# Roots through logarithm and exponential, masks added by VectorE, four turned tiles and four split slots in a two-block fp32 transformer kernel

## The chip, the cores and the metric

The kernel runs on one core of one Trainium2 chip. The metric is device time of one execution in microseconds; the median of several runs is compared. The input is one sequence of 512 positions with 1024 features.

## The reference, cut to what matters

Two transformer blocks follow each other. The first has a recurrent branch, a window attention and a feed-forward part; the second has two layers, one with two attention forms side by side and one with differential attention. Cut to what the change touches:

```python
def _rmsnorm(t, g):                      # also layer_norm: (y-mean)*rsqrt(var+eps)
    return t * lax.rsqrt(jnp.mean(t*t, -1, keepdims=True) + eps) * g

# block 1: 16 query heads, 4 key heads, window of 128 in blocks of 128
q = rope(rmsnorm(q)); k = rope(rmsnorm(k))            # norm per head of 64
s = where(valid, q @ k.T / 8, -inf)                   # 128 queries x 256 keys
m = max(max(s), sink); e = exp(s - m)
o = e / (sum(e) + exp(sink - m)) @ v
x = x + merge(recurrent, o) @ w_out
x = x + square(relu(rmsnorm(x) @ w_up)) @ w_down
x = x + (p @ w_p) * sigmoid(rmsnorm(x) @ w_gate)
# block 2, layer 0: 8 heads with a fixed mask of three dilated windows (the mixture),
# and 8 latent heads
cq = rms_norm(h_q); qb = cq @ w_q_up; qb = concat(qb[:64], rope(qb[64:96]))
ckv = rms_norm(h_kv); kv = ckv @ w_kv_up
x = layer_norm(ALPHA * x + concat(mixture, softmax(qb @ kb.T) @ vb) @ w_out)
x = layer_norm(ALPHA * x + conv_ffn(x))
x = x + sigmoid(x @ w_gate) * (p @ w_p)
# layer 1: the same with 8 heads of (softmax(q1 k1) - lam * softmax(q2 k2)) @ v,
# and an RMS norm of every head's output
```

All of it is fp32. The weights are read once, 195 MB in 359 pieces.

## The kernel before, in words

**Tiles.** Activations lie transposed, 128 features by 512 positions to a tile. Every product is made as three fp32r matmuls: an operand is split into a rounded part (`hi`) and the rest (`lo`), and hi·hi, lo·hi and hi·lo go into one PSUM bank (L1226, L1227, L1228 in the helper `product`). The split of an activation is one ACT instruction for `hi` (L1426) and one subtraction for `lo`, on DVE (L1609, L1841) or POOL (L1942).

**Weights.** A piece of weights is eight 128x128 tiles. SP loads it into one of three raw slots, ACT rounds it (L1401), POOL subtracts (L1915), and the split pair lies in a split slot until TensorE has used it. There are three split slots `w_hi`/`w_lo`; the tile `mask_hi`/`mask_lo` has room for two more (`EXTRA_A`, `EXTRA_B`), which the plan switches on and off (`slot_on`, `slot_off`), since that tile also holds the window band, the mixture masks and a third turned tile (`ptx`). So there are four slots at the start, five from the window attention to the first embedding product (`embed(0)`), three until the latents, four in the latents, five in the following norm and feed-forward part, four in the second embedding and the differential attention, and five to the end.

**The order.** `make_plan()` writes one list of steps; `weave()` interleaves streams (weight products of the next head, scores and softmax of this one, values of the one before) by given shares. Each engine walks the same list and does its part of each step, so an instruction stands behind everything that the list has put before it on its engine.

**Attention.** A score step makes 128 queries by 512 keys in one of the banks 2 to 4 (L1346 or the helper's three lines). DVE takes the negative maximum (L1780), ACT the exponential with its sum (L1523), DVE the reciprocal and the scaling (L1786, L1789). A *turn* (L1232, four transposes through TensorE with the identity) puts 128 keys by 512 queries into bank 5 or 6, ACT and DVE split it into a `pt` pair, and the *pv* step multiplies it with the head's values into bank 7 (`times_values`, L694). In the mixture two `pt` pairs exist, and a turn and a pv alternate; the latents and the differential attention have a third pair in half of the mask tile.

**Masks.** The window attention adds a band by one more matmul per head and block, identity times band (L1307, 64 of them). The mixture adds its mask by two more per score step, identity times `mask_hi` and `mask_lo` (L1334, L1335, 32 of each); the mask tile is filled after the first embedding product, by four loads, four ACT roundings (L1519) and four POOL subtractions (L1964).

**Roots.** A norm's sums come out of TensorE in a bank. ACT takes the square root (L1434, layer norm L1546), DVE the reciprocal (L1622, L1829), a copy spreads the few values over 512 columns (L1627, L1831), TensorE turns the result into place. Square root and exponential lie in different tables of ACT, and a table load stands in front of each when the other was used before. `warm_root` puts the load of the root's table ahead of a layer norm.

**Latent heads.** For each head a product gives the query, which DVE multiplies by the spread root (L1809), multiplies the rotated half by the sine (L1811), and POOL multiplies the other by the cosine and adds them (L1969, L1971). ACT then rounds the 96 rows (L1426 `qk_hi` 96x512).

## Time and profile before

| what | value |
|---|---|
| median of 3 runs | 2630.08 us (2626.74 to 2632.47) |
| profiled execution, own time | 2629.4 us |
| its span | 2628.1 us |
| mean granted TensorE clock | 0.959 of full |
| PE / DVE / ACT / POOL busy | 94% / 42% / 41% / 43% |
| matmuls, weight loads | 10820 each |
| longest chain, share of the span | PE 71%, DVE 11%, ACT 8%, POOL 6%, issue 3% |

The profile's times are those of one execution, microseconds from the span's start. The busy share of TensorE contains time in which it ran at the lower of its two clock levels (granted clock 0.50), so a stage is read from its windows: length, PE busy, and granted clock together. A matmul of 128x512 starts 0.23 us after the one before when nothing is waited for and the clock is full. A number in square brackets in a row is the idle time of that engine before the instruction, and what ended it.

### The profile page before, as it was taken

How to read it: one execution, taken by the hardware profiler on the slowest of the kernel's cores; microseconds unless marked ns; L12 is line 12 of the kernel's file. 1: busy time of each engine (PE TensorE's matmuls, PEld its weight loads, DVE VectorE, ACT ScalarE, POOL GpSimd, SP SyncE). 2: the span in 40 equal slices, each digit the busy share in tenths (PEclk: the TensorE clock that was granted, in tenths of full speed). 3: DMA queues.
4: the chain of work that ended last, by engine and by line, in shares of the span. 5: the costliest groups of instructions: out<-in, count | busy, mean ns of one | idle time of the engine just before them, and what ended most of it. 6: DMA issues, size and time to landing. Idle time of an engine off the chain costs nothing.

```text
span 2628.1 us, 28273 instructions
## 1 busy us (share of the span) xinstructions
PE 2458.3 (94%) x10820; PEld 1957.3 (74%) x10820; DVE 1112.4 (42%) x1795; ACT 1066.9 (41%) x1705; POOL 1138.3 (43%) x570
## 2 busy tenths in 40 slices
PE   5989998999999998998778999999899998999999
PEld 4667776877888876676566888888667776888887
DVE  4656467331222134554563413125477744312134
ACT  3453347533223334344442523234455644423233
POOL 5322455564444445333434444444544424444452
PEclk8999998999999999998888999999999998999999
DMA  3101222322223222111002233322211112323331
GB/s 130 41 25 49 81 80 72 102 96 86 94 92 112 97 87 65 41 48 38 32 17 72 81 104 98 98 96 65 90 57 57 50 55 66 103 96 97 99 96 62
DMA packets 57013, 198.95 MB, mean 76 GB/s; under 512 B 6448, under 2 KB 6832, under 8 KB 56880
## 3 DMA queue, kind: packets, MB, share of 16 engines
q1 hardware_dynamic: 55584, 194.87, 23.2%
q10 hardware_dynamic: 1296, 2.27, 0.2%
q8 instruction: 87, 1.43, 0.2%
q14 instruction: 46, 0.38, 0.0%
HBM read 195.02 MB, written 2.10 MB: 75 GB/s over the span
## 4 chain that ended last, share of the span: by engine, by line
PE 71%; DVE 11%; ACT 8%; POOL 6%; issue 3%; DMA 1%; DVEq 0%; POOLq 0%; ACTq 0%; SPq 0%
PE bank L1226 21%; PE bank L1227 21%; PE bank L1228 21%; PE bank L1232 2%; POOL w_lo L1915 1%; DVE t_tiles L1774 1%; POOL t_tiles L1975 1%; DVE stats_sb L1780 1%; ACT w_hi L1401 1%; ACT t_tiles L1523 1%; DVE pt_lo L1609 1%; PE bank L1369 1%; DMA m_tiles<-in_p 1%; PE bank L1279 1%; ACT qk_hi L1426 1%
## 5 line engine op out<-in xcount | busy, mean ns | idle before, releaser
L1915 POOL TENSOR_TENSOR w_lo<-w_raw,w_hi 128x1024 fp32r<-128x1024 f32 x238 | 572.6, 2407 | 775.5 <-ACT w_hi L1401 747.7
L1915 POOL TENSOR_TENSOR mask_lo<-w_raw,mask_hi 128x1024 fp32r<-128x1024 f32 x121 | 292.8, 2421 | 325.6 <-ACT mask_hi L1401 314.7
L1226 PE MATMUL bank<-a_hi,w_hi 128*128 128x512 f32 x996 | 403.7, 405 | 19.3 <-POOL a_lo L1942 13.8
L1228 PE MATMUL bank<-a_hi,w_lo 128*128 128x512 f32 x996 | 394.4, 396 | 0.0
L1227 PE MATMUL bank<-a_lo,w_hi 128*128 128x512 f32 x996 | 394.2, 396 | 0.0
L1226 PE MATMUL bank<-h_hi,w_hi 128*128 128x512 f32 x864 | 348.0, 403 | 10.3 <-issue 5.1
L1227 PE MATMUL bank<-h_lo,w_hi 128*128 128x512 f32 x864 | 338.8, 392 | 0.0
L1228 PE MATMUL bank<-h_hi,w_lo 128*128 128x512 f32 x864 | 338.6, 392 | 0.0
L1401 ACT ACTIVATE w_hi<-w_raw 128x1024 fp32r<-128x1024 f32 x226 | 237.1, 1051 | 219.6 <-PE bank L1228 182.3
L1226 PEld LDWEIGHTS bank<-a_hi,w_hi 128*128 128x128 f32 x996 | 191.3, 192 | 62.4 <-issue 23.2
L1228 PEld LDWEIGHTS bank<-a_hi,w_lo 128*128 128x128 f32 x996 | 190.7, 191 | 41.8
L1227 PEld LDWEIGHTS bank<-a_lo,w_hi 128*128 128x128 f32 x996 | 191.5, 192 | 38.6 <-issue 1.2
L1763 DVE SCALAR_TENSOR_TENSOR x_resid<-x_resid,bank 128x512 f32<-128x512 f32 x104 | 71.0, 684 | 329.1 <-PE bank L1228 329.1
L1226 PE MATMUL bank<-a_hi,mask_hi 128*128 128x512 f32 x516 | 205.3, 398 | 0.7 <-DVE a_lo L1841 0.7
L1226 PEld LDWEIGHTS bank<-h_hi,w_hi 128*128 128x128 f32 x864 | 163.9, 190 | 56.0 <-issue 22.9
L1228 PE MATMUL bank<-a_hi,mask_lo 128*128 128x512 f32 x516 | 202.4, 392 | 0.0
L1227 PE MATMUL bank<-a_lo,mask_hi 128*128 128x512 f32 x516 | 202.3, 392 | 0.0
L1227 PEld LDWEIGHTS bank<-h_lo,w_hi 128*128 128x128 f32 x864 | 164.0, 190 | 35.4 <-issue 2.9
L1228 PEld LDWEIGHTS bank<-h_hi,w_lo 128*128 128x128 f32 x864 | 163.6, 189 | 34.8
L1226 PE MATMUL bank<-h_hi,mask_hi 128*128 128x512 f32 x432 | 171.1, 396 | 4.5 <-DVE h_lo L1609 3.4
L1228 PE MATMUL bank<-h_hi,mask_lo 128*128 128x512 f32 x432 | 168.7, 390 | 0.0
L1227 PE MATMUL bank<-h_lo,mask_hi 128*128 128x512 f32 x432 | 168.7, 390 | 0.0
(314 smaller groups left out, 3926.4 us busy)
## 6 DMA issues: line engine op xcount, KB each, us to landing
w_raw<-in_weights SPq DMA_DIRECT2D x359, 512.0 KB, 3.5
x_resid<-in_x ACTq DMA_DIRECT2D x8, 256.0 KB, 9.5
out<-x_resid SPq DMA_DIRECT2D x8, 256.0 KB, 2.1
m_tiles<-in_p SPq DMA_DIRECT2D x6, 256.0 KB, 3.0
t_tiles<-in_mask SPq DMA_DIRECT2D x4, 256.0 KB, 3.2
mats<-in_mats SPq DMA_DIRECT2D x1, 320.0 KB, 8.5
cos_sb<-in_rope SPq DMA_DIRECT2D x1, 256.0 KB, 9.2
sin_sb<-in_rope SPq DMA_DIRECT2D x1, 256.0 KB, 9.7
```

The lines of the kernel that those rows point to most:

```text
L1226: pe.matmul(out, w_parts[0], x_parts[0], start=start, stop=False)
L1227: pe.matmul(out, w_parts[0], x_parts[1], start=False, stop=False)
L1228: return pe.matmul(out, w_parts[1], x_parts[0], start=False, stop=stop)
L1232: done = pe.transpose(out[:, i * P:(i + 1) * P], tile, ident)
L1279: done = pe.matmul(bank[:, tt * s.n:(tt + 1) * s.n], ap(part)[:, tt * P:(tt + 1) * P], cols, start=i == 0, stop=i == len(s.buf) - 1)
L1369: done = pe.matmul(var[:, at + tt:at + tt + 1], tile[:, tt * P:(tt + 1) * P], ones[:, 0:1], start=start and tt == 0, stop=stop and tt == 3)
L1401: act.activation(hi, raw[:, x % RAW_SLOTS, :], ACT.Copy).then_inc(*up("w_rounded_act", "w_hi", x))
L1426: act.activation(pair(s.buf)[0][rows], ap(s.tmp)[rows], ACT.Copy).then_inc(*up("act_rounded", "hi", op, i))
L1523: act.activation(ap(s.buf), bank, ACT.Exp, bias=st[:, 0:1], accum_out=st[:, 1:2]).then_inc(*up("act_value", "exp", *s.key))
L1609: dve.tensor_tensor(lo[rows], ap(s.tmp)[rows], f32(hi[rows]), ALU.subtract).then_inc(*up("dve_rest", "lo", op, i))
L1763: dve.scalar_tensor_tensor(x_sb[:, n, :], x_sb[:, n, :], s.arg, bank, ALU.mult, ALU.add).then_inc(*up("dve_value", "x", stage, n))
L1915: pool.tensor_tensor(lo, raw[:, x % RAW_SLOTS, :], f32(hi), ALU.subtract).then_inc(*signal("w_rest", "w_lo", x))
```

## The change

1. The inverse root becomes exp(−½·ln(value)) on ACT, from one table with the softmax's exponential; the table is loaded at marked places (`logs`). DVE makes one Newton step with two small instructions and the spread, which now multiplies two broadcast inputs. The factor of the latent query's norm moves into the logarithm's scale.
2. The window's band is no longer a matmul: a DVE instruction per head (`tensor_tensor_reduce`) reads the bank and the band, writes the negative sum to SBUF and gives the minimum; the exponential reads SBUF. The bank is free after this instruction instead of after the exponential.
3. The mixture's masks likewise: one such instruction in place of the negative maximum, in place of two matmuls. The mask lies as one fp32 tile of 896 columns, from which each score step takes a shifted part, loaded early by two transfers; the split masks go.
4. There are four split slots throughout, and no extra slots.
5. In the latent heads the spread root is multiplied by cosine and sine once; per head remain one multiplication and one 32-row addition on DVE, and nothing on POOL but the splits. The query's split comes after the key's in the list.
6. `times_values` makes four turns first and then four pv steps, with four pairs (three `pt` and one borrowed); the shares in `weave()` change with it.

```diff
-RAW_SLOTS, SPLIT_SLOTS = 3, 3
-EXTRA_A, EXTRA_B = SPLIT_SLOTS, SPLIT_SLOTS + 1
+RAW_SLOTS, SPLIT_SLOTS = 3, 4
+NO_MAXIMUM = float(2 ** 120)
...
# times_values
-        behind, moved = len(room) - 1, []
-        for ct in range(4 + behind):
+        moved = []
+        for ct in range(8):
...
-            if ct >= behind:
-                c = ct - behind
+            else:
+                c = ct - 4
...
# list of the latent heads (qkv_latent)
-        p.add("q_up", hh, n=hh, bank=got[0], buf=m[0], tmp=m[1],
-              before=p.take(m[0], ("hi", "lat_q", hh), ("lo", "lat_q", hh)), before_tmp=p.take(m[1], ("q_rot", hh)))
-        p.split("lat_q", hh, q_dst, m[0], (("q_rot", hh),), free, rows=slice(0, B_DIM))
+        p.add("q_up", hh, n=hh, bank=got[0], buf=m[hh % 2], before=p.take(m[hh % 2], ("hi", "lat_q", hh), ("lo", "lat_q", hh)))
...
+        p.split("lat_q", hh, q_dst, m[hh % 2], (("q_rot", hh),), free, rows=slice(0, B_DIM))
...
-        weave((part, steps), (softmax, 4), (values, 8 if slot == n_ab + 2 else 5, 0.12))
+        weave((part, steps), (softmax, 4), (values, 12 if slot == n_ab + 2 else 8, 0.05))
...
# TensorE: window scores, mixture scores
-                    pe.matmul(out, q_lo[rows, cols], k_hi[rows, keys], start=False, stop=False)
-                    done = pe.matmul(out, ident_r[:, :], band_r[:, 2 * P - width:2 * P], start=False, stop=True)
+                    done = pe.matmul(out, q_lo[rows, cols], k_hi[rows, keys], start=False, stop=True)
...
-                if mask:
-                    q.wait_ge(("mask_hi", 3), ("mask_lo", 3))
-                    pe.matmul(bank, ident_r[:, :], mask_hi[:, qt, :], start=False, stop=False)
-                    done = pe.matmul(bank, ident_r[:, :], mask_lo[:, qt, :], start=False, stop=True)
...
# ACT: root
-                act.activation(inv, bank[:, 0:4 * s.n], ACT.Sqrt, bias=eps_col(eps), scale=scale).then_inc(*up("act_value", "root", *s.key))
+                act.activation(log, bank[:, 0:4 * s.n], ACT.Ln, bias=eps_col(eps * over), scale=scale * over).then_inc(*up("act_value", "log", *s.key))
+                q.wait_ge(("log", *s.key))
+                act.activation(inv, log, ACT.Exp, scale=-0.5).then_inc(*up("act_value", "inverse", *s.key))
...
# DVE: root, window scores, mixture scores, latent query
+                dve.scalar_tensor_tensor(tmp, bank[:, 0:4 * s.n], eps / scale, inv, ALU.add, ALU.mult).then_inc(*up("dve_value", "newton", *s.key))
+                q.wait_ge(("newton", *s.key))
+                dve.scalar_tensor_tensor(tmp, tmp, -0.5 * scale * over, inv, ALU.mult, ALU.mult).then_inc(*up("dve_value", "newton_step", *s.key))
+                q.wait_ge(("newton_step", *s.key))
+                spread(ap(s.tmp), tmp, inv, 4 * s.n).then_inc(*up("dve_spread", "spread", *s.key))
...
-                dve.tensor_reduce(nm, bank.rearrange("p (h c) -> p h c", h=2)[:, :, 0:width], AX.X, ALU.max, negate=True
-                                  ).then_inc(*up("dve_value", "nmax1", *s.key))
+                for u in range(2):
+                    at = slice(u * 2 * P, u * 2 * P + width)
+                    dve.tensor_tensor_reduce(ap(s.buf)[:, at], bank[:, at], band[:, 2 * P - width:2 * P], -1.0, NO_MAXIMUM, ALU.add, ALU.min,
+                                             nm[:, u:u + 1]).then_inc(*up("dve_value", "nmax1", *s.key, u))
...
+            elif s.kind == "scores" and s.arg[3]:
+                at = 3 * P - s.n * P
+                q.wait_ge(("scores", *s.key), ("load", "mask", 1), *s.before)
+                dve.tensor_tensor_reduce(ap(s.buf), bank, mask[:, at:at + S], -1.0, NO_MAXIMUM, ALU.add, ALU.min, stat(s.i)[:, 0:1]
+                                         ).then_inc(*up("dve_value", "masked", *s.key))
...
+                dve.tensor_tensor(rstd[PE_ROWS], rstd[PE_ROWS], cos_t[PE_ROWS], ALU.mult).then_inc(*up("dve_value", "root_cos"))
+                dve.tensor_tensor(rstd[ROT_ROWS], rstd[ROT_ROWS], sin_t[ROT_ROWS], ALU.mult).then_inc(*up("dve_value", "root_table"))
...
-                dve.tensor_tensor(ap(s.tmp)[PE_ROWS], ap(s.buf)[ROT_ROWS], sin_t[ROT_ROWS], ALU.mult).then_inc(*up("dve_value", "q_sin", hh))
+                dve.tensor_tensor(ap(s.buf)[PE_ROWS], ap(s.buf)[PE_ROWS], ap(s.buf)[ROT_ROWS], ALU.add).then_inc(*up("dve_value", "q_rot", hh))
...
# POOL: latent query, masks
-                pool.tensor_tensor(raw_q, raw_q, cos_t[PE_ROWS], ALU.mult).then_inc(*signal("pool_value", "q_cos", hh))
-                q.wait_ge(("q_cos", hh), ("q_sin", hh))
-                pool.tensor_tensor(raw_q, raw_q, ap(s.tmp)[PE_ROWS], ALU.add).then_inc(*signal("pool_value", "q_rot", hh))
```

How the order moves, first on ACT, in one latent head. Before (`pt_hi` rounds a turned tile, `qk_hi` 96x512 is the query, 64x512 the key, L1523 the exponential):

```order
L1426 ACTIVATE pt_hi<-bank6 128x512
L1426 ACTIVATE qk_hi<-m_tiles 96x512
L1523 ACTIVATE t_tiles,stats_sb<-bank2,stats_sb 128x512
L1426 ACTIVATE pt_hi<-bank5 128x512
L1426 ACTIVATE qk_hi<-m_tiles 64x512
L1426 ACTIVATE mask_hi<-bank6 128x512
L1523 ACTIVATE t_tiles,stats_sb<-bank3,stats_sb 128x512
L1426 ACTIVATE pt_hi<-bank5 128x512
```

and now, for one head (L1495 is the exponential, L1400 the rounding):

```order
L1400 ACTIVATE pt_hi<-bank6 128x512
L1495 ACTIVATE t_tiles,stats_sb<-bank3,stats_sb 128x512
L1400 ACTIVATE pt_hi<-bank5 128x512
L1400 ACTIVATE pt_hi<-bank6 128x512
L1495 ACTIVATE t_tiles,stats_sb<-bank4,stats_sb 128x512
L1400 ACTIVATE qk_hi<-m_tiles 64x512
L1400 ACTIVATE qk_hi<-m_tiles 96x512
L1400 ACTIVATE a_hi<-bank5 128x512
```

The query's rounding stood ahead of an exponential and a turned tile; it now stands behind the key's, with three turned tiles ahead of it.

On TensorE, in the mixture, before, from a score step (bank 4) to the pv that follows (bank 7):

```order
L1226 MATMUL bank4<-qk_hi 128x512
L1227 MATMUL bank4<-qk_lo,qk_hi 128x512
L1228 MATMUL bank4<-qk_hi,qk_lo 128x512
L1334 MATMUL bank4<-mask_hi,ident_r 128x512
L1335 MATMUL bank4<-mask_lo,ident_r 128x512
L1226 MATMUL bank7<-pt_hi,v_hi 128x512
```

and now, from a unit's last score step in the latents (bank 3) to the unit's first turn (`bank6<-mats,t_tiles`):

```order
L1212 MATMUL bank3<-qk_hi 128x512
L1213 MATMUL bank3<-qk_lo,qk_hi 128x512
L1214 MATMUL bank3<-qk_hi,qk_lo 128x512
L1212 MATMUL bank7<-a_hi,v_hi 128x512
L1213 MATMUL bank7<-a_lo,v_hi 128x512
L1214 MATMUL bank7<-a_hi,v_lo 128x512
L1212 MATMUL bank0<-a_hi,w_hi 128x512
L1213 MATMUL bank0<-a_lo,w_hi 128x512
L1214 MATMUL bank0<-a_hi,w_lo 128x512
L1218 MATMUL bank1<-mats,m_tiles 128x128 x4
L1218 MATMUL bank6<-mats,t_tiles 128x128 x4
```

No identity product is left in a score step, and in the latents seven rows stand between the last score step and the turn that needs its softmax. Before there were sixteen rows there (two pv, one weight product, a turn of values, a score step of the next head and a weight product).

On DVE, in the mixture, a masked score step is now this (ISA is the new instruction, its second row the accumulator's read-out), where a TENSOR_REDUCE of bank 4 stood:

```order
L1761 ISA t_tiles,stats_sb<-bank4,mask 128x512
L1761 ISA stats_sb 128x1
L1772 RECIPROCAL stats_sb<-stats_sb 128x1
L1775 TENSOR_SCALAR t_tiles<-t_tiles,stats_sb 128x512
L1799 TENSOR_TENSOR m_tiles<-bank0,rstd_sb 128x512
L1801 TENSOR_TENSOR m_tiles<-m_tiles 32x512
```

The last two rows are the latent query's multiplication and its 32-row addition, which POOL had.

## Rows read from the trace of the kernel before

**Rows 1.** The page: busy time and share of the span, by engine.
```profile
PE 2458.3 (94%) x10820; PEld 1957.3 (74%) x10820; DVE 1112.4 (42%) x1795; ACT 1066.9 (41%) x1705; POOL 1138.3 (43%) x570
```

**Rows 2.** Windows by stage: start:end, length, busy and count per engine, PE clock, DMA.
```profile
66.00:264.00 198.00, 183.99 (x854) 136.96 (x853) 119.28 (x290) 86.00 (x230) 52.49 (x29) 0.95 0.12 38
996.00:1062.00 66.00, 55.54 (x210) 40.56 (x211) 28.93 (x38) 26.43 (x43) 36.65 (x21) 0.90 0.24 72
1063.00:1209.00 146.00, 144.57 (x642) 105.58 (x640) 73.87 (x134) 63.49 (x121) 46.19 (x24) 1.00 0.16 49
1266.00:1386.00 120.00, 91.78 (x397) 71.16 (x396) 68.82 (x134) 49.62 (x107) 43.94 (x29) 0.87 0.06 18
1914.00:2112.00 198.00, 191.38 (x927) 140.54 (x926) 148.74 (x264) 116.22 (x224) 91.27 (x53) 0.99 0.18 54
```

**Rows 3.** Timeline of TensorE: start, duration, then two heads of a window score.
```profile
233.99 0.38 PE L1307 MATMUL bank<-mask_hi,ident_r 128*128 128x256 f32 x1
234.31 0.38 PE L1304 MATMUL bank<-qk_hi,h_hi 64*128 64x256 f32 x1
```

**Rows 4.** Waits of TensorE for the window's roots: total, times, longest.
```profile
PE bank L1232 <- DVE m_tiles L1627: 14.3, 7, 4.9
```

**Rows 5.** Timeline of ACT at one root of the window attention.
```profile
145.39 1.28 ACT L1434 ACT_TABLE_LOAD   x1
146.68 0.27 ACT L1434 ACTIVATE inv_sb<-bank,small 128x8 f32<-128x8 f32 x1
```

**Rows 6.** DVE operations near the new one: count, nanoseconds least/median/most.
```profile
L1780 DVE TENSOR_REDUCE stats_sb<-bank x128: 673/681/692, 1042.4 to 2125.3; 128x1 f32<-128x512 f32 x128
...
L1609 DVE TENSOR_TENSOR pt_lo<-bank,pt_hi x103: 674/692/693, 98.3 to 2141.9; 128x512 fp32r<-128x512 f32 x103
...
L1820 DVE TENSOR_TENSOR t_tiles<-t_tiles x24: 683/1190/2435, 1418.1 to 2566.8; 128x512 f32<-128x512 f32 x24
...
L1786 DVE RECIPROCAL stats_sb<-stats_sb x128: 148/153/165, 1046.6 to 2128.2; 128x1 f32<-128x1 f32 x128
```

**Rows 7.** Timeline of ACT, POOL and TensorE around the first embedding and the masks.
```profile
1000.70 0.76 PE L1226 MATMUL bank<-h_hi,w_hi 128*128 128x512 f32 x1 [5.08 <-issue]
...
1019.59 2.18 ACT L1519 ACTIVATE mask_hi<-t_tiles 128x512 fp32r<-128x512 f32 x4
...
1020.28 5.10 POOL L1964 TENSOR_TENSOR mask_lo<-t_tiles,mask_hi 128x512 fp32r<-128x512 f32 x4 [2.53 <-ACT mask_hi L1519]
```

**Rows 8.** Timeline of TensorE: the mask products of a mixture score step.
```profile
1206.42 0.51 PE L1334 MATMUL bank<-mask_hi,ident_r 128*128 128x512 f32 x1
1206.76 0.39 PE L1335 MATMUL bank<-mask_lo,ident_r 128*128 128x512 f32 x1
1206.99 0.60 PE L1232 MATMUL bank<-mats,t_tiles 128*128 128x128 f32 x4
```

**Rows 9.** Latents: first turns of two heads, one head's query, softmax and turned tile.
```profile
1270.41 0.66 PE L1232 MATMUL bank<-mats,t_tiles 128*128 128x128 f32 x4 [3.50 <-DVE pt_lo L1609]
...
1314.48 0.49 DVE L1789 TENSOR_SCALAR t_tiles<-t_tiles,stats_sb 128x512 f32<-128x512 f32 x1
...
1322.10 1.35 POOL L1971 TENSOR_TENSOR m_tiles<-m_tiles 32x512 f32<-32x512 f32 x1
...
1323.49 0.63 ACT L1426 ACTIVATE qk_hi<-m_tiles 96x512 fp32r<-96x512 f32 x1 [4.72 <-POOL m_tiles L1971]
...
1324.03 0.67 ACT L1523 ACTIVATE t_tiles<-bank,stats_sb 128x512 f32<-128x512 f32 x1
...
1324.69 0.58 ACT L1426 ACTIVATE pt_hi<-bank 128x512 fp32r<-128x512 f32 x1
...
1345.50 1.12 PE L1232 MATMUL bank<-mats,t_tiles 128*128 128x128 f32 x4 [5.11 <-DVE mask_lo L1609]
...
L1969 POOL TENSOR_TENSOR m_tiles<-m_tiles,cos_sb x8: 1522/1787/1792, 1229.8 to 1357.1; 32x512 f32<-32x512 f32 x8
```

**Rows 10.** Timeline of ACT: a weight piece after the layer norm.
```profile
1475.82 1.06 ACT L1401 ACTIVATE w_hi<-w_raw 128x1024 fp32r<-128x1024 f32 x1 [4.27 <-DMA w_raw<-in_weights]
```

More of the change, by code:

```diff
@@ L285, in make_plan @@
     qk = [("qk", i) for i in range(4)]
-    pt = [("pt", i) for i in range(2)]
+    pt = [("pt", i) for i in range(3)]
     X = [("x", i) for i in range(8)]
-    def slot_on(slot, *events):
-        p.add("slot_on", slot, before=events)
-    def slot_off(slot):
-        p.offs[slot] = p.offs.get(slot, 0) + 1
-        p.add("slot_off", slot, p.offs[slot])
-        return (("slot_freed", slot, p.offs[slot]),)
     class Moment:
@@ L329, in root @@
             p.add("root", self.norm, n=2 if per_head else 1, bank=b, buf=inv, tmp=self.parts[0],
-                  before=p.take(inv, ("spread", self.norm)), before_tmp=(("sums", self.norm),), arg=(scale, eps, factor))
+                  before=p.take(inv, ("spread", self.norm)), before_tmp=(("sums", self.norm),), arg=(scale, eps, over))
         def bcast(self, b):
@@ L334, in bcast, with rstd_from @@
             p.bank_open[b] = False
-    def rstd_from(mom, got, out, frees, scale, eps, factor=None):
-        mom.root(got, scale, eps, factor=factor)
+    def rstd_from(mom, got, out, frees, scale, eps, over=1):
+        mom.root(got, scale, eps, over=over)
         def end():
@@ L375, in make_plan @@
     p.add("constants")
-    p.take(t[7], ("band",))
     def rotate(key, src, src_after, dst_op, dst_i, dst_home, dst_free, matrix, s0, s1, first_bank=(0, 2)):
@@ L665, in make_plan @@
     p.flush()
-    slots_freed = slot_off(EXTRA_A) + slot_off(EXTRA_B)
-    for qt in range(4):
-        p.add("load_mask", qt, n=qt, buf=t[2 + qt], before=p.take(t[2 + qt], ("mask_hi", qt), ("mask_lo", qt)))
+    p.add("load_mask", before=(("nmax1", 1, 7, 1, 1),))
     embed(0, "ple", h, "ab", a, (("tile", "ab_latent", 5),), True)
-    p.add("masks", buf=tuple(t[2:6]), before=slots_freed)
+    p.add("logs")
     def softmax_map(unit, q, k, rows, probs, turned, mask=False, second=False):
@@ L678, in softmax_map @@
             b = p.next_of("scores", [2, 3, 4])
-            before = p.this_bank(b, ("exp", unit, qt))
+            before = p.this_bank(b, ("masked" if mask else "exp", unit, qt))
             home = probs[qt] if not second else p.next_of("second", m[6:8])
@@ L1219, in tensor_program @@
         order.clear()
-        idle = [*range(SPLIT_SLOTS), EXTRA_B]
+        idle = list(range(SPLIT_SLOTS))
         held = {}
@@ L1330, in tensor_program @@
                     q.wait_ge(("kpe_copied", k_i % 2, 1))
-                done = product(bank, (q_hi[rows, cols], q_lo[rows, cols]), (k_hi[rows], k_lo[rows]), True, not mask)
-                if mask:
-                    q.wait_ge(("mask_hi", 3), ("mask_lo", 3))
-                    pe.matmul(bank, ident_r[:, :], mask_hi[:, qt, :], start=False, stop=False)
-                    done = pe.matmul(bank, ident_r[:, :], mask_lo[:, qt, :], start=False, stop=True)
-                done.then_inc(*up("mm_done", "scores", unit, qt))
+                product(bank, (q_hi[rows, cols], q_lo[rows, cols]), (k_hi[rows], k_lo[rows]), True, True
+                        ).then_inc(*up("mm_done", "scores", unit, qt))
             elif s.kind == "scores2":
@@ L1515, in scalar_program @@
                     act.activation(g, bank, ACT.Sigmoid).then_inc(*up("act_value", "ple_gate", layer, n))
-            elif s.kind == "masks":
-                for qt in range(4):
-                    q.wait_ge(("load", "mask", qt), *s.before)
-                    act.activation(mask_hi[:, qt, :], ap(s.buf[qt]), ACT.Copy).then_inc(*up("act_rounded", "mask_hi", qt))
+            elif s.kind == "scores" and s.arg[3]:
+                st = stat(s.i)
+                q.wait_ge(("masked", *s.key))
+                act.activation(ap(s.buf), ap(s.buf), ACT.Exp, bias=st[:, 0:1], scale=-1.0, accum_out=st[:, 1:2]).then_inc(*up("act_value", "exp", *s.key))
             elif s.kind in ("scores", "softmax"):
@@ L1580, in vector_program, with spread @@
         chunk = [0]
+        def spread(out, step, inv, n):
+            wide = [part.unsqueeze(2).to_broadcast([P, n, S // n]) for part in (step, inv)]
+            return dve.scalar_tensor_tensor(out.rearrange("p (g d) -> p g d", g=n), wide[0], 1.5, wide[1], ALU.add, ALU.mult)
         def round_until(c):
@@ L1905, in pool_program @@
         pool = q.engine
[L1906 to L1910 removed]
+        chunk = [0]
         def rest(x):
```

172 lines of the change are left out of this document (74 added, 98 removed).

## The prediction, made blind

> **What bounds the kernel now.** I read the page first. TensorE is busy 94% of the span, DVE, ACT and POOL each under 44% [rows 1]. So work taken from TensorE is worth something only in stages where it never waits, and elsewhere only a shorter wait counts. The windows by stage sort this out [rows 2]. In the mixture (1063 to 1209) TensorE is busy 144.6 of 146 us at full clock: saturated. In the window attention (66 to 264) it is busy 184 of 198. In the latents (1266 to 1386) it is busy only 91.8 of 120 at a granted clock of 0.87: there a chain over the other engines sets the pace, and the gaps cost clock as well. The stretch of the first embedding and the masks (996 to 1062) is similar, 55.5 of 66 at 0.90. The differential attention (1914 to 2112) leaves 6.6 us idle in 198. Then I looked into each stage's timeline and waits.
>
> **Window attention: band off TensorE.** An identity product of 256 columns holds TensorE for 0.32 us, the distance to the next product's start [rows 3]. There are 48 of these and 16 of half the width: 48 x 0.32 + 16 x 0.16 = 18 us. TensorE is busy 93% of the stage, so I count nine tenths, 16 us; the rest becomes waiting. DVE takes the work over. In place of one reduction of a bank it does two halves with a read-out each. Neither is in the trace. The nearest rows are a reduction of a bank (0.68), a subtraction of bank and SBUF (0.69), and at the other end two SBUF inputs with a median of 1.19 and up to 2.43; a read-out I take like a one-column reciprocal, 0.15 [rows 6]. I choose 0.69 for 512 columns, since the new instruction also reads one bank and one SBUF tile and the subtraction's least and most lie 0.02 apart. With start-up twice that is some 0.45 us more per step, 32 x 0.45 = 14 us more on DVE, which is busy 119 of 198 [rows 2]: 133 in 178, hidden beside TensorE.
>
> The Trainium skill ("SBUF — State Buffer", section "Who interferes with whom") says that a DVE instruction with two SBUF inputs contends with GpSimd reading SBUF, and one with at most one SBUF input does not. The trace agrees: 674 to 693 ns against 683 to 2435 [rows 6]. By the rule the mask instruction stays at 0.69 but the new spread, with its two SBUF inputs, can be slowed. At the contended median instead, the mixture's term below would be 4 us smaller (8 x 0.5).
>
> **Roots.** TensorE waits 14.3 us in seven places for a spread root [rows 4]. Such a chain is a table load 1.28, root 0.27 [rows 5], reciprocal 0.15 [rows 6], then the copy. Now it is two ACT instructions (0.54), two small DVE ones (0.30) and the spread, without a load: 0.84 against 1.70, so 0.86 us less. Seven times that is 6; I take 4, because the spread may be dearer than the copy (bounds +3 to -6). The window attention together: -20 (bounds -8 and -24; -8 if half of the product time turns into waits).
>
> The Trainium skill ("ScalarE: Activation LUTs", section "What ACT_TABLE_LOAD costs") gives 1283 ns for the load and another 1380 ns of drain for each switch. The load agrees, but the next ACT instruction starts 1.29 us after the load's start [rows 5], so no such drain shows here. By the page the seven roots would give 10 us more, -30 instead of -20; I go by the row.
>
> The four layer norms keep no load on the path before (it was put ahead), so there the new chain is longer: one more ACT and one more DVE instruction, 0.27 + 0.15 and two hand-overs, 0.6 to 0.8 each, +3 in all (bounds +1 to +5).
>
> **First embedding and masks.** With three split slots a weight piece is rounded late, after uses that stand before it in ACT's order, and TensorE waits 5.08 us at 1000.70 with no releaser but the order itself [rows 7]. Four slots let it be split a piece (24 products, 24 x 0.23 = 5.4 us) earlier, so this gap goes. The mask's split, 2.18 us on ACT and 5.10 on POOL [rows 7], stands ahead of the next pieces; it disappears. That gives about 3 us, since POOL needs 2.4 per piece in that time. With a granted clock of 0.90 in these 66 us [rows 2], about 13 us run at half, and I give back a quarter: 3. Sum -11 (bounds -6 and -14).
>
> **Mixture.** The two identity products take 0.57 from the first's start to the next instruction's [rows 8]; of this 0.11 (0.34 against the usual 0.23) is the step from a 64-row score to a 128-row product and stays. 32 x 0.46 = 14.7 us in a saturated stage. What is late next is the softmax. The first turn of a unit now stands 3 products behind the last score step: 2.1 us including a values turn, where five products and a score step with masks stood. The softmax of that step takes the DVE instruction and read-out 0.84, the exponential 0.67 with a read-out of 0.15, reciprocal 0.15 and scaling 0.49 [rows 6, 9]: 2.3 us plus hand-overs. Each of eight slots loses 0.5 to 1.5, so -14.7 + 8 = -7 (bounds -15 and +2, the upper with the instruction at 1.7).
>
> **Latents.** Eight heads. A slot lasts (1345.50 - 1270.41)/4 = 18.8 us [rows 9]. What ends last: POOL's two instructions, 1.79 and 1.35, end at 1323.45; ACT's rounding of the query waited 4.72 us for them, with the turned tile's rounding at 1324.69 queued behind it; TensorE's turns stood idle 3.50 and 5.11 us for such a tile. With POOL out of the chain and the query's rounding behind the key's, 3.1 us go: 15.7. The four turns come first with a pair each, so no turn waits for a pair. What is left on TensorE is some 39 products at 0.23 and 5 turns at 0.44, 11.2 us. DVE has four reductions, reciprocals and scalings (5.3), four `pt` subtractions (2.8) and two to three others (2.8), 10.9. The two alternate: softmax 2.3 us against only seven rows, 1.8 us, between the last score step and the first turn, then the split of a turned tile (0.58 + 0.69) before the first pv. I count 3 us of such waits: 14.5. The clock, 0.87 now, returns part. Taken as 14.5, eight heads give -34; the first and the last have other company, so -32. Bounds: 15.7 throughout, -25; 12.5, which is TensorE's own time and one wait, -50.
>
> **Differential attention.** TensorE waits 6.6 us in 198 [rows 2]. The table loads on ACT go and the fourth pair adds freedom: -3 (0 to -6.6).
>
> **Four slots where there were five.** After a layer norm the pieces split ahead are used first, and the piece behind them waits for its load: ACT sat 4.27 us for it at 1475.82 [rows 10]. One slot less begins the restart 5.4 us later in relation to TensorE's need. What slack there is at the restart I put at some 3.8 us (two such norms, the last embedding and the recurrent part have it), so 1.7 us late each, 4 x 1.7 with little recovery: +6 (bounds 0 and +12). In the steady feed-forward stages a piece lasts 5.4 us on TensorE against 1.05 and 2.4 on ACT and POOL, so four are enough.
>
> **Sum.** -20 - 11 - 7 - 32 - 3 + 6 + 3 = -64. The profiled execution took 2629.4 us (span 2628.1); 2629.4 - 64 = 2565.4. The median of the runs is 0.7 above that execution: 2566.
>
> **The rivals.**
> *Waits swallow what TensorE gives up.* The softmax becomes the pace in window and mixture, and the latents only lose POOL's part: -8 - 8 + 0 - 25 + 0 + 6 + 3 = -32, 2598. For it: the short distance to the first turn. Against: DVE is at half load in the mixture (73.9 of 146). Chance 0.24.
> *All of it counts.* Window -24, masks -14, mixture -15, latents -50, differential -6, slots +3, norms +2: -104, 2526. For it: a stage that stops waiting also gets its clock back (0.87 and 0.90 now). Against: DVE and TensorE are nearly equal in a latent slot. Chance 0.15.
> *The new DVE instruction is dear,* and DVE becomes the bound in window and mixture. At P us per 512 columns DVE has 52 + 32(P + 0.15) us in the mixture (73.9 less 32 x 0.68) and 99 + 32P + 9.6 in the window. Against 146 and 198 us before, that is 64P - 178; the other terms are -37, so it decides from P = 3.4. At 3.6 the time is 2645, slower. For it: the operation isn't in the trace. Against: even the worst row near it is 2.43 [rows 6]. Chance 0.05.
> *No change*: the removed waits return elsewhere, -5 to +5. Every saturated stage speaks against it. Chance 0.03.
>
> **How the numbers follow.** My forecast, 2566, has 0.53. Its neighbours at 2598 and 2526 are both faster. The range 2528 to 2604 leaves a little over 1 in 10 above (half of the dear instruction, no change, a weaker swallowing) and less than 1 in 10 below. A measurement can tell 0.2%, 5 us, from no change. Faster by more than that: 0.53 + 0.24 + 0.15 = 0.92, less 0.01 for a further unknown; within it 0.03; slower 0.06.
>
> **What would show it right or wrong.** In the changed profile: the latent slots, first turn to first turn, at 14 to 15 us with TensorE's clock near 0.95 (at 15.7 or more the swallowing rival, under 13 the full one). The mixture stage 5 to 10 us shorter, with a wait of TensorE at each slot's first turn for `pt_lo` or for the scaling of the last softmax. The new DVE instruction between 0.65 and 0.75 us for 512 columns; from 1.7 the mixture gains nothing. No 5 us gap in the first embedding. Short waits for weight pieces, 1 to 3 us each, at the first products after the layer norms. The forecast is wrong if TensorE's idle time in the latents is still near 28 of 120 us, or if the feed-forward stages, saturated now, show waits for split weights.

## The result, and the profile after

The changed kernel takes 2618.11 us (median of 8, 2614.07 to 2623.82) against 2632.87 in the same comparison (median of 8): a ratio of 0.9946, interval 0.9932 to 0.9961. It is about 15 us faster, where 64 were forecast, and outside the range. The profiled execution took 2614.07 us, its span is 2612.4.

Both kernels make the same 2872 weight products in the same order, so one can lay the traces side by side: take the start of the same weight product in both, and the distance between two of them is the time of a stage. Pieces of weights (eight products each) are numbered from 0. Every stage time is that of one profiled execution.

| stage (pieces) | before | after | difference | forecast |
|---|---|---|---|---|
| start, first roots (0-4) | 55.67 | 57.23 | +1.6 | |
| window attention (4-20) | 217.47 | 212.42 | -5.1 | -20 |
| recurrent part's end (48-54) | 32.64 | 35.52 | +2.9 | +6 for all four slots |
| two RMS norms (66-72, 132-138) | 86.09 | 89.54 | +3.4 | |
| first embedding (138-145) | 45.47 | 38.35 | -7.1 | -11 with the next |
| masks, first mixture heads (145-150) | 58.80 | 63.21 | +4.4 | |
| mixture (150-162) | 145.46 | 146.08 | +0.6 | -7 |
| latents (162-168) | 159.42 | 133.09 | -26.3 | -32 |
| first layer norm (174-180) | 55.87 | 56.82 | +1.0 | +3 for four |
| differential attention (252-276) | 249.74 | 261.14 | +11.4 | -3 |
| its layer norm (276-288) | 101.69 | 99.64 | -2.1 | |

The first feed-forward stage is equal to a hundredth (326.40 us for 60 pieces, both times). So the change gained about 41 us in four places and gave 25 back in seven. How far such a stage time repeats can be read from the runs below, in which most stages keep the changed code: the window attention took 208.6 to 214.8 us in six of them, the mixture 146.0 to 147.8, the latents 133.1 to 135.9, the differential attention 261.1 to 264.1, the first layer norm 55.7 to 57.2 and that of the differential attention 98.9 to 100.9. So the +1.0 at the first layer norm is not set apart from nothing. The layout of the profile has moved little: the page's line of busy times, to be held against [rows 1], is

```profile
PE 2418.3 (93%) x10692; PEld 1923.9 (74%) x10692; DVE 1135.2 (43%) x1951; ACT 1041.0 (40%) x1696; POOL 1108.7 (42%) x551
```

TensorE has 128 matmuls and 40 us less, yet the span only 16. The windows of the four attention stages, cut at the pieces of the table (columns as in [rows 2]), first before, then after:

```profile
68.03:285.50 217.47, 202.16 (x943) 150.97 (x942) 132.04 (x315) 94.05 (x249) 57.27 (x31) 0.95 0.12 39
1077.97:1223.43 145.46, 137.92 (x606) 101.69 (x605) 76.07 (x140) 66.49 (x126) 42.60 (x22) 0.95 0.15 46
1223.43:1382.85 159.42, 123.03 (x524) 94.67 (x524) 89.16 (x174) 67.43 (x143) 61.47 (x39) 0.86 0.07 24
1877.33:2127.07 249.74, 234.67 (x1101) 170.52 (x1101) 173.97 (x315) 141.95 (x272) 113.01 (x65) 0.97 0.19 58
...
69.54:281.96 212.42, 184.41 (x880) 138.62 (x878) 140.53 (x418) 82.50 (x245) 57.20 (x31) 0.95 0.13 40
1077.39:1223.46 146.07, 129.11 (x567) 94.00 (x566) 81.11 (x164) 67.11 (x129) 42.57 (x22) 0.94 0.15 46
1223.46:1356.55 133.09, 111.26 (x514) 86.56 (x515) 88.18 (x175) 64.64 (x138) 35.02 (x22) 0.94 0.08 24
1852.03:2113.17 261.14, 235.10 (x1101) 169.72 (x1101) 173.69 (x321) 129.43 (x266) 112.99 (x65) 0.97 0.18 56
```

In the window attention TensorE now idles 28.0 us where it idled 15.3, at the same clock: of 17.8 us less work 12.7 became waiting. In the mixture it idles 17.0 us where it idled 7.5. In the latents the clock rose from 0.86 to 0.94. Which waits took the place is told by the waits of TensorE (line, releaser, total, times, longest). Here are the first ones from 62 to 292 us, around the window attention, before and after; then, after, those from 1040 to 1223 us, which take in the stretch ahead of the mixture, and those of the differential attention:

```profile
PE bank L1232 <- DVE m_tiles L1627: 13.2, 6, 4.9
PE bank L1226 <- DVE pt_lo L1609: 4.1, 3, 2.4
...
PE bank L1218 <- DVE m_tiles L1561: 19.9, 7, 5.4
PE bank L1212 <- DVE pt_lo L1590: 8.0, 8, 2.5
...
PE bank L1218 <- DVE t_tiles L1775: 9.2, 4, 4.1
PE bank L1258 <- DVE m_tiles L1598: 8.8, 1, 8.8
...
PE bank L1218 <- DVE t_tiles L1780: 8.8, 6, 2.3
PE bank L1212 <- DVE rstd_sb L1625: 4.8, 2, 4.0
PE bank L1218 <- DVE m_tiles L1893: 4.2, 5, 0.8
```

L1627 and L1561 are the spread root, before and after; L1775 and L1780 the scaling of the last probabilities, which a unit's first turn (L1218) waits for. The one wait of 8.8 us in the mixture isn't new, it was 6.7 before. The root's wait is longer than before, though the table load is gone. ([rows 4] counts the whole run; between the pieces of the stage it is 8.3 us in five places before and 14.6 in six after.) Around the root of [rows 5], on ACT and then on DVE:

```profile
145.50 0.25 ACT L1409 ACTIVATE inv_sb<-bank,small 128x8 f32<-128x8 f32 x1
145.78 0.21 ACT L1411 ACTIVATE inv_sb<-inv_sb 128x8 f32<-128x8 f32 x1
...
146.02 0.17 DVE L1603 SCALAR_TENSOR_TENSOR inv_sb<-bank,inv_sb 128x8 f32<-128x8 f32 x1 [1.09 <-ACT inv_sb L1411]
146.22 0.80 DVE L1605 SCALAR_TENSOR_TENSOR inv_sb<-inv_sb 128x8 f32<-128x8 f32 x1
147.05 0.69 DVE L1561 SCALAR_TENSOR_TENSOR m_tiles<-inv_sb 128x512 f32<-128x512 f32 x1
```

Logarithm and exponential cost what was thought. The second of the two small DVE instructions, eight columns wide, takes 0.80 us instead of 0.15: the one that reads bank and SBUF takes 0.17, the one that reads SBUF twice waits. Over all 23 of them:

```profile
L1605 DVE SCALAR_TENSOR_TENSOR inv_sb<-inv_sb x23: 161/188/2169, 34.6 to 2135.7; 128x4 f32<-128x4 f32 x13, 128x8 f32<-128x8 f32 x10
```

The eight from 61 to 184 us take 0.17 to 1.6 and sum to 8.4 us. What the slow ones wait for can be read beside them: each of the eleven that took over 0.7 us ended 0.02 us after a subtraction on POOL that was running when it began, and the seven with no POOL instruction beside them took 0.16 to 0.17. On POOL and then DVE, for the longest:

```profile
595.55 2.34 POOL L1903 TENSOR_TENSOR w_lo<-w_raw,w_hi 128x1024 fp32r<-128x1024 f32 x1
...
595.74 2.17 DVE L1605 SCALAR_TENSOR_TENSOR inv_sb<-inv_sb 128x4 f32<-128x4 f32 x1
```

The new instruction for masks is just what the prediction took it to be, to be held against [rows 6]:

```profile
L1761 DVE CUSTOM_DVE_ANT_0 t_tiles<-bank,mask x32: 675/692/694, 1040.5 to 1231.3; 128x512 f32<-128x512 f32 x32
L1761 DVE DVE_READ_ACCUMULATOR2_ANT stats_sb<- x32: 76/84/85, 1041.1 to 1231.9; 128x1 f32 x32
```

### The profile page after: what moved, and what is told of

The parts are those of the page before. It is cut to its first block, busy times and chain, and to the rows that moved or that the text cites. A ratio compares the mean times of both kernels' runs of the same rounds, so it can differ in the third digit from the quotient of the medians.

```text
span 2612.4 us, 28100 instructions
## 1 busy us (share of the span) xinstructions
PE 2418.3 (93%) x10692; PEld 1923.9 (74%) x10692; DVE 1135.2 (43%) x1951; ACT 1041.0 (40%) x1696; POOL 1108.7 (42%) x551
## 4 chain that ended last, share of the span: by engine, by line
PE 62%; DVE 18%; ACT 10%; POOL 5%; issue 4%; DMA 1%; DVEq 0%; POOLq 0%; ACTq 0%; SPq 0%
PE bank L1212 19%; PE bank L1214 19%; PE bank L1213 19%; PE bank L1218 2%; POOL w_lo L1903 2%; ACT w_hi L1375 2%; DVE stats_sb L1766 2%; DVE t_tiles L1775 1%; DVE pt_lo L1590 1%; DVE t_tiles L1755 1%; POOL t_tiles L1953 1%; ACT t_tiles L1429 1%; DVE x_resid L1827 1%; POOL m_tiles L1944 1%; PE bank L1343 1%
## 5 line engine op out<-in xcount | busy, mean ns | idle before, releaser
L1903 POOL TENSOR_TENSOR w_lo<-w_raw,w_hi 128x1024 fp32r<-128x1024 f32 x359 | 864.2, 2410 | 1132.1 <-ACT w_hi L1375 1095.4
L1212 PE MATMUL bank<-a_hi,w_hi 128*128 128x512 f32 x1512 | 615.3, 407 | 27.7 <-POOL a_lo L1931 13.3
L1214 PE MATMUL bank<-a_hi,w_lo 128*128 128x512 f32 x1512 | 596.3, 394 | 0.0
L1213 PE MATMUL bank<-a_lo,w_hi 128*128 128x512 f32 x1512 | 596.0, 394 | 0.0
L1212 PE MATMUL bank<-h_hi,w_hi 128*128 128x512 f32 x1296 | 518.9, 400 | 13.1 <-DVE rstd_sb L1625 4.8
L1214 PE MATMUL bank<-h_hi,w_lo 128*128 128x512 f32 x1296 | 507.3, 391 | 0.0
L1213 PE MATMUL bank<-h_lo,w_hi 128*128 128x512 f32 x1296 | 507.2, 391 | 0.0
L1375 ACT ACTIVATE w_hi<-w_raw 128x1024 fp32r<-128x1024 f32 x339 | 354.8, 1050 | 330.2 <-PE bank L1214 309.5
L1212 PEld LDWEIGHTS bank<-a_hi,w_hi 128*128 128x128 f32 x1512 | 288.7, 191 | 101.9 <-issue 36.1
L1213 PEld LDWEIGHTS bank<-a_lo,w_hi 128*128 128x128 f32 x1512 | 289.1, 191 | 56.3 <-issue 1.7
L1218 PE MATMUL bank<-mats,t_tiles 128*128 128x128 f32 x524 | 86.8, 291 | 38.8 <-DVE t_tiles L1775 15.6
L1218 PEld LDWEIGHTS bank<-mats,t_tiles 128*128 128x128 f32 x524 | 66.9, 150 | 66.3 <-DVE t_tiles L1775 20.1
L1400 ACT ACTIVATE h_hi<-t_tiles 128x512 fp32r<-128x512 f32 x54 | 34.1, 632 | 150.8 <-DVE t_tiles L1627 41.0
```

The lines of the kernel that those rows point to most:

```text
L1212: pe.matmul(out, w_parts[0], x_parts[0], start=start, stop=False)
L1213: pe.matmul(out, w_parts[0], x_parts[1], start=False, stop=False)
L1214: return pe.matmul(out, w_parts[1], x_parts[0], start=False, stop=stop)
L1218: done = pe.transpose(out[:, i * P:(i + 1) * P], tile, ident)
L1375: act.activation(hi, raw[:, x % RAW_SLOTS, :], ACT.Copy).then_inc(*up("w_rounded_act", "w_hi", x))
L1400: act.activation(pair(s.buf)[0][rows], ap(s.tmp)[rows], ACT.Copy).then_inc(*up("act_rounded", "hi", op, i))
```

## The experiments

Each was compared with the kernel before on its own chip; a kernel's stage times come from its profile in the same way as above. The changed kernel ran again as a yardstick in the second set.

**1. Newton values in PSUM.**

```diff
-                inv, tmp = inv_sb[:, s.buf[1], 1, 0:4 * s.n], inv_sb[:, s.buf[1], 2, 0:4 * s.n]
+                inv, tmp = inv_sb[:, s.buf[1], 1, 0:4 * s.n], bank[:, 64:64 + 4 * s.n]
```

> The two Newton values of a root are written to spare columns of the sums' PSUM bank instead of SBUF, so that each of these DVE instructions, and the spread, has one SBUF input. Theory A (the root chain lost its gain because the second Newton step and the spread wait for POOL): the second step, now 0.8 to 1.6 us in the window attention and 2.2 at 596, falls to about 0.17 at every place, TensorE's waits for spread roots in the window fall from 14.6 us to 7 to 9, and the whole is 6 to 10 us shorter than the changed kernel. Rival B (the chain is held by the rounding that stands ahead of the root on ACT, or the small instruction is slow for another reason): the step stays at 0.8 to 1.6 us or the time moves by less than 2 us.

Ratio 0.9903 (0.9879 to 0.9927). The small step is now the same everywhere, and from 60 to 290 us TensorE's wait for the spread root is 12.2 us in six places instead of 19.9 in seven:

```profile
L1605 DVE SCALAR_TENSOR_TENSOR bank<-bank,inv_sb x23: 170/171/175, 34.4 to 2133.2; 128x4 f32<-128x4 f32 x13, 128x8 f32<-128x8 f32 x10
...
PE bank L1218 <- DVE m_tiles L1561: 12.2, 6, 4.7
```

Counted between the pieces of the stage, as the expectation's 14.6 was, the wait falls to 7.5 us, as expected. Start 54.9 (-2.3), window 209.4 (-3.0, although the granted clock was 0.93 here against 0.95), the first of the two RMS norms 46.0 (-2.6): 7.9 us in those stages. The second norm also shows 1.6 less, but its step had taken 0.16 us already; there the time follows the granted clock, 0.92 or 0.96, with and without this repair. By the ratios the whole is some 11 us shorter than the changed kernel, a little over the 6 to 10 expected. Theory A holds. The first half of rival B holds for a part of what remains: the logarithm at 142.40 starts 3.5 us after its sums are done, behind a rounding on ACT that had waited 4.11 us for the rotation.

**2. The first turn later in a slot.**

```diff
-        weave((part, steps), (softmax, 4), (values, 12 if slot == n_ab + 2 else 8, 0.05))
+        weave((part, steps), (softmax, 4), (values, 12 if slot == n_ab + 2 else 8, 0.16))
...
-              (diff_values(slot - 2) if 0 <= slot - 2 < C_HEADS else None, 14 if slot == C_HEADS + 1 else 9))
+              (diff_values(slot - 2) if 0 <= slot - 2 < C_HEADS else None, 14 if slot == C_HEADS + 1 else 9, 0.08))
```

> Only the place of the values stream is changed: its first turn comes later in a slot, 0.16 instead of 0.05 of the slot in the mixture and latents, 0.08 of the slot later in the differential attention; four turns still stand ahead of four pv steps. Theory A (the first turn of a unit now reaches TensorE before the unit's last softmax): the waits of first turns for the scaled probabilities, 8 to 9 us in the mixture and 9.8 us in the differential attention, halve or vanish, the mixture is 5 to 8 us shorter and the differential attention 5 to 10. Rival B (four turns in a row are the trouble, wherever they begin, since two banks and ACT's and DVE's splits hold them back): the waits move from the first turn to later turns or pv steps and the time stays within 3 us.

Ratio 0.9909 (0.9892 to 0.9926), a sum of two opposite answers. Mixture 135.3 (-10.7), the stretch before it 58.8 (-4.4), latents 129.9 (-3.2): theory A, and more than expected. Differential attention 276.2 (+15.0): the miss. There the wait moved to later turns, which need a bank that DVE's split has not yet emptied, as rival B said:

```profile
PE bank L1218 <- DVE pt_lo L1590: 14.8, 6, 2.8
PE bank L1320 <- ACT t_tiles L1495: 4.4, 7, 0.8
PE bank L1258 <- ACT m_tiles L1403: 4.4, 7, 1.8
```

**3. The differential attention alternating again** (old loop, three pairs, old shares).

```diff
-        yield from times_values(unit, (("probs", ("c", hh, 1), 3),), t[4 * (hh % 2):4 * (hh % 2) + 4], hh % 2, True, True, [*pt, a[7]],
+        yield from times_values_alternating(unit, (("probs", ("c", hh, 1), 3),), t[4 * (hh % 2):4 * (hh % 2) + 4], hh % 2, True, True, pt,
```

> Only the differential attention goes back to turns that alternate with pv steps over three pairs, with its old shares; all else is as changed. Theory A (its 11.4 us were lost by the order of turns and pv): the differential attention returns to 249 to 251 us between its first and last weight pieces, against 261.1 now and 249.7 before, so 10 to 12 us less. Rival B (they were lost by the root, the table or the single count of split slots): 258 or more, less than 3 us gained.

Ratio 0.9913 (0.9889 to 0.9936). The stage takes 252.0 us, 9.1 less than changed and 2.3 more than before, just above the 249 to 251 expected. Its first waits are again those of before, the first turn's has 0.8 left:

```profile
PE bank L1276 <- ACT m_tiles L1421: 6.0, 6, 2.1
...
PE bank L1236 <- DVE t_tiles L1798: 0.8, 1, 0.8
```

So the order of turns and pv, with its pairs and shares, lost most of it, not the root or the table.

**4. The mixture alternating again** (two pairs, old shares and start; masks by VectorE).

```diff
+        how, room = (times_values_alternating, pt[0:2]) if i < 8 else (times_values, [*pt, a[6]])
...
+        weave((part, steps), (softmax, 4), (values, 5, 0.12) if vals < n_a else (values, 12 if slot == n_ab + 2 else 8, 0.05))
```

> Only the mixture goes back to a turn and a pv alternating over two pairs, with its old shares and start; its masks stay with VectorE, and the latents stay as changed. Theory A (the 14.7 us of mask products were given back at each unit's first turn): the mixture, 146.1 us between its weight pieces 150 and 162 now and 145.5 before, falls to 134 to 138. Rival B (the softmax through SBUF and the two more DVE rows are the pace whatever the order of turns): 143 or more.

Ratio 0.9899 (0.9879 to 0.9919). The mixture takes 136.8 us, 9.3 less than changed and 8.7 less than before. Of the 32 masked score steps 20 lie between these pieces, 20 x 0.46 = 9.2 us of products: the removal is worth nearly what was worked out, once the first turn no longer comes too early.

**5. The changed kernel again, and three repairs together** (experiment 1, the start at 0.16 in mixture and latents, experiment 3).

> The changed kernel as it is, as the yardstick on the same chip. All theories: 0.993 to 0.996 of the kernel before, and the same stage times as its first profile within 3 us a stage: 212 in the window attention, 146 in the mixture, 133 in the latents, 261 in the differential attention.

> The changed kernel with three repairs: the Newton values in PSUM, the first turn at 0.16 of the slot in mixture and latents, the differential attention alternating with three pairs. Theory A (three separate losses): their gains add, 9 (roots) + 18 (mixture, latents and the stretch before) + 9 (differential attention) = 36 us less than the changed kernel, a ratio of 0.980 to 0.984 to the kernel before. Rival B (the repairs share one cause or the clock takes the gain back): 15 to 22 us, 0.987 to 0.990.

The yardstick: 0.9950 (0.9935 to 0.9965), with 212.5, 146.0, 133.1 and 263.9 us in the four stages. The repairs: 0.9805 (0.9786 to 0.9825), 2580.72 us; 41 less than the changed kernel's 2621.46. The gains add, a little more than the 36 expected: mixture 135.4, latents 129.6, differential attention 250.4, RMS norms 85.3.

**6. The same with the first turn at 0.24.**

> As the three repairs, with the first turn at 0.24 of the slot in mixture and latents. Theory A (it is enough that the first turn stands behind the last softmax): no more is gained in the mixture (135 us, as at 0.16), and the last pv steps begin to press on the next slot, so it is the same within 4 us. Rival B (softmax still late at 0.16): 3 to 6 us less in the mixture.

Ratio 0.9779 (0.9763 to 0.9795), 2574.95 us. Mixture 137.7, so nothing more there, and latents 124.3, 5 us less, which neither theory had named. In the total the median is 6 us less, but the two intervals overlap, and two feed-forward stages of this profile were 8 us longer: the gain in the latents is one profile's, not shown in the total.

**7. The latents alternating again** (three pairs, old shares and start; one execution).

```diff
+        how, room = (times_values, [*pt, h[7]]) if i < 8 else (times_values_alternating, pt)
```

> Only the latents go back to turns alternating with pv steps over three pairs, with their old shares and start; the query's rotation stays off POOL and behind the key. Theory A (the latents' 26 us came from taking POOL's two instructions out of the chain and from the query's place): the stage keeps 130 to 137 us against 133.1 now and 159.4 before. Rival B (they came from four turns in a row with four pairs): 148 to 156 us.

The stage takes 144.0 us, between the two expectations. Of the 26.3 us gained, 15.4 came without the four turns and 10.9 with them. Theory A's two causes, the rotation off POOL and the query's place, are not told apart within the 15.4, which holds the rest of the change too. TensorE's waits there are for split tiles, as before:

```profile
PE bank L1231 <- DVE pt_lo L1609: 12.8, 10, 1.8
PE bank L1237 <- DVE pt_lo L1609: 9.7, 6, 2.8
```

**8. Products put back into the window attention** (one execution).

```diff
+                    for _ in range(2):
+                        pe.matmul(out, q_hi[rows, cols], k_hi[rows, keys], start=True, stop=True)
```

> The changed kernel with TensorE work put back into the window attention: the first of a head's three score products is issued three times instead of once (the later issue overwrites the earlier), 128 products of 64 rows and 256 or 128 columns more, some 0.11 us each at full clock, 13 to 15 us in all. Theory A (in the window attention the pace is set by waits for roots, probabilities and turned tiles, which is why taking out the identity products gave so little): the stage, 212.4 us now, grows by 3 to 8 us. Rival B (TensorE is the pace there, and the gain was lost to something else): it grows by 12 us or more.

The stage takes 214.3 us, 1.9 more than in the first profile of the changed kernel. The granted clock had moved as well, to 0.97 from 0.95, so that difference is too small. Experiment 2 leaves the window's code as changed, and its profile has the same clock; the windows of both, first experiment 2, then this one:

```profile
68.82:277.42 208.60, 181.39 (x879) 136.33 (x878) 140.61 (x418) 82.61 (x245) 57.21 (x31) 0.97 0.13 41
...
69.61:283.92 214.31, 194.59 (x1007) 151.56 (x1006) 139.76 (x418) 82.82 (x245) 57.29 (x31) 0.97 0.14 40
```

TensorE is busy 13.2 us more and the stage is 5.7 us longer: within theory A's 3 to 8, and rival B's 12 is out either way. The waits shrank to make room, against the changed kernel the root's from 19.9 to 17.1 and the turned tiles' from 8.0 to 4.2:

```profile
PE bank L1218 <- DVE m_tiles L1563: 17.1, 7, 5.4
PE bank L1212 <- DVE pt_lo L1592: 4.2, 4, 2.5
```

TensorE alone is not the pace there: of a microsecond of its work less than half shows in the time.

**9. Three repairs, two starts** (0.16 in the mixture, 0.32 in the latents).

> The three repairs with the first turn at 0.16 of the slot in the mixture and at 0.32 in the latents (0.24 in both gave 137.7 and 124.3 us, 0.16 in both 135.4 and 129.6). Theory A (the later the turns of the latents, the longer the last softmax has, while the mixture needs no more): mixture 135 to 136, latents 119 to 124, total 2 to 7 us less than with 0.24, 0.975 to 0.978 of the kernel before. Rival B (at 0.32 the pv steps of one head press on the softmax of the next): latents 126 or more, total no better than 0.978.

Ratio 0.9766 (0.9747 to 0.9785), 2573.49 us, the fastest version measured here, though not set apart from 0.24 in both. Mixture 135.4 as expected; latents 130.1, so theory A missed them and rival B's "126 or more" came. Its mechanism is not shown: later turns do wait for a free bank, as in experiment 2's differential attention, but they do so at 0.24 as well. What differs is the granted clock, at nearly the same idle time (18.2 and 18.8 us). First 0.24, then 0.32:

```profile
1200.55:1324.87 124.32, 106.17 (x518) 83.11 (x519) 89.42 (x177) 64.96 (x140) 34.53 (x22) 0.99 0.09 26
PE bank L1236 <- DVE pt_lo L1608: 12.5, 8, 2.0
...
1191.37:1321.43 130.06, 111.31 (x514) 87.20 (x515) 88.28 (x176) 65.02 (x139) 34.50 (x22) 0.93 0.08 25
PE bank L1236 <- DVE pt_lo L1608: 12.8, 7, 2.0
```

Whether the later start or the single execution made the clock lower is open.

This profile's window attention took 201.8 us where the same code took 209.4 in experiment 5. In the ninth piece there the granted clock was 0.91 in one and 0.70 in the other, and the piece took 17.98 and 22.64 us. Profiles of this stage are compared with the clock beside them for that reason, and differences under 5 us at different clocks are not read.

## Why the prediction was wrong

**The step that failed most: the window attention, -20 forecast, -5.1 measured.** The prediction counted nine tenths of the products' 18 us because TensorE was busy for 93% of the stage. The removal is real, 17.8 us of busy time, but 12.7 of them turned into waits. Experiment 8 shows the same from the other side: at the same clock 13.2 us put back cost 5.7. So it is less than half, not nine tenths. With the roots repaired as well the stage is 8 us shorter than before at a lower clock (209.4 at 0.93) and 16 at a higher one (201.8 at 0.97). A busy share of 93% was read as nine tenths of a bound. The first rival, waits that swallow what TensorE gives up, was right for this stage, with its -8. That the waits come from a chain over POOL's rotation, ACT's rounding, the root and the splits is read from the timeline of single roots, as at 142.40 in experiment 1; how much each of its links holds (waits of 12.2 us for roots, 7 for turned tiles) no run takes apart.

**The roots: -4 forecast within the window's -20, about +2 measured in the chains.** From the first step on ACT to the end of the spread, the seven chains of the window attention took 16.6 us before, 18.6 after and 12.3 in experiment 1. The prediction took 0.84 against 1.70 us for each of seven, but only five of the stage's seven have a table load in front, and at the other two the copy that was replaced had itself been slow (2.07 us instead of 0.43). The larger error is in the new chain, and this is the step where a rule was at hand and not carried through: it said that the spread with two SBUF inputs can be slowed, and the Newton step, with the same kind of inputs, was priced at 0.15 like a reciprocal. It took 0.8 to 1.6 us beside POOL, up to 2.17, and ate the table load's 1.28. The spread itself, which the prediction had warned of, was slowed once in 27 (2.81 us); elsewhere the step in front of it had done the waiting. The Trainium skill ("SBUF — State Buffer", section "Who interferes with whom") says that a VectorE instruction with two SBUF inputs contends with a GpSimd instruction that reads SBUF; experiment 1 is that rule tried on this step, and agrees: with one input in PSUM all 23 take 0.17. The RMS norms outside the window, which the prediction did not price at all, lost 3.4 us: 1.8 at the first, with the step of 2.17, where the repair gives 2.6 back, and 1.7 at the second, whose step took 0.16 and whose granted clock was 0.92 instead of 0.96.

**The differential attention: -3 forecast, +11.4 measured.** The prediction worked out the distance from the last score step to the first turn for the mixture and the latents, and passed over the differential attention with "adds freedom". The same order acts there: the first turn of a head comes 1.2 to 2.3 us too early (8.8 us in six), and the bank that a turn shares with the norm's product is late by another 0.84 each. Experiment 3 gives 9.1 back. That the four-turn order is a loss there was not foreseen.

**The mixture: -7 forecast, +0.6 measured.** The mechanism was named, a stall at each first turn, and its size was off: experiments 2 and 4 put it at 9 to 11 us against the 8 taken, in a stage that holds 20 of the 32 masked steps. The clock had little part in it: 0.95 before, 0.94 changed, 0.95 in both experiments. In the stretch before the mixture another 4.4 us went the same way, to the first unit's first turn (4.1). The DVE instruction's price was right to 0.01 us. Around one such turn, on ACT, DVE and TensorE:

```profile
1097.10 0.72 ACT L1491 ACTIVATE t_tiles<-t_tiles,stats_sb 128x512 f32<-128x512 f32 x1
...
1095.76 0.69 DVE L1627 TENSOR_TENSOR m_tiles<-m_tiles 128x512 f32<-128x512 f32 x1 [1.19 <-POOL m_tiles L1944]
1096.37 0.68 DVE L1761 CUSTOM_DVE_ANT_0 t_tiles<-bank,mask 128x512 f32<-128x512 f32 x1
...
1098.14 0.92 DVE L1775 TENSOR_SCALAR t_tiles<-t_tiles,stats_sb 128x512 f32<-128x512 f32 x1
...
1099.12 1.11 PE L1218 MATMUL bank<-mats,t_tiles 128*128 128x128 f32 x4 [2.13 <-DVE t_tiles L1775]
```

The masked sum stood behind a rotation that waited 1.19 us for POOL, and the scaling took 0.92 instead of 0.49. The prediction's 2.3 us plus hand-overs had left out what is queued ahead on DVE.

**First embedding and masks: -11 forecast, -2.7 measured.** The 5.08 us gap went as said (-7.1 in that stage). What the mask's split had covered came out: TensorE now waits 3.45 us for the split of the last embedded tile at 1022.5, and then for the first turn.

**The latents: -32 forecast, -26.3 measured.** The slot is 15 to 16 us instead of 18.8, the clock rose, and the four turns were needed as well as the rest: experiment 7 splits the gain into 10.9 and 15.4. The prediction's 14.5 is reached only with the first turn later (13.6 to 15.3 at 0.24).

**Four slots and layer norms: +6 and +3 forecast.** +2.9 stands at the end of the recurrent part, in all eleven profiles of the new code (35.3 to 35.7 against 32.6). The sign that the prediction named also came: behind each of the four layer norms TensorE now waits 1.5 to 1.6 us for a weight's rounding, where it did so at one before. Over the whole run:

```profile
PE bank L1212 <- ACT w_hi L1375: 6.7, 5, 1.6
```

That is near the 1.7 us a place that was taken, at other places. The layer norm term had the wrong sign: TensorE's longest waits inside the first and the third fell from 9.93 to 7.67 and from 10.28 to 8.13 us, which hides the former in the table. No run here has five slots or the old root in the layer norms alone, so neither cause is shown.

The sum, in short: three losses that the change brings with it, roots waiting for POOL, first turns that come too early in the mixture and the latents, and the order of turns in the differential attention, hide 41 us. With them repaired the kernel is at 0.977 to 0.981, near what the forecast said of the change itself (0.976), but not by its terms: the window attention gives 8 us instead of 20 (16 in experiment 9's profile, at a higher clock) and the mixture 10 instead of 7.

## What to carry to other kernels

A stage at 93% busy need not be a stage that TensorE bounds: ask what the next engine's chain would take with those products gone, or put a few products in and see what they cost, at the same granted clock. When the order of a consumer is changed, work out the distance from producer to first consumer in every stage that uses the new order, with what is queued ahead on the producer's engine. And price a tiny VectorE instruction by where its inputs lie, not by its columns.

## What was not expected of the hardware

An instruction of four or eight columns on VectorE took 0.17 us with one input in PSUM and up to 2.17 us with both in SBUF, until a subtraction on POOL had ended. The combined sum-and-minimum reading bank and SBUF took 0.692 us for 512 columns, as the prediction had taken it and hardly more than the negated maximum that it replaced (0.681), and 0.084 for its read-out.
